# Experts' weights in pieces of 2 MB: two neighbouring ring slots filled by one transfer

**Profile.** The page is one execution under the profiler, slowest core; times in us unless marked ns, Lnnn a source line. Parts: engine busy times, 40 slices in busy tenths (PEclk is TensorE's granted clock), DMA queues, the critical chain, the costliest instruction groups (busy, mean ns, idle before and its releaser), DMA issues.

```text
span 1822.6 us, 26911 instructions
## 1 busy us (share of the span) xinstructions
PE 1668.0 (92%) x9786; PEld 954.6 (52%) x9787; DVE 717.2 (39%) x1763; ACT 363.1 (20%) x990; POOL 122.4 (7%) x160
## 2 busy tenths in 40 slices
PE   7998998899989999897889999999998999899987
PEld 6666776788878577665333333333333333333333
DVE  4664787677543322523323223232322222222223
ACT  2333534545222100311101010010101010101012
POOL 2000211122111000040000000000000000000000
PEclk8998999899999899998999999999999999999999
DMA  8872663553233543592999999999999999999995
GB/s 200 157 130 48 89 102 79 85 104 106 88 110 118 168 145 121 195 332 108 394 401 419 416 419 416 419 416 418 417 418 417 418 417 418 418 417 418 417 417 212
DMA packets 146249, 501.81 MB, mean 275 GB/s; under 512 B 10673, under 2 KB 72530, under 8 KB 113248
## 3 DMA queue, kind: packets, MB, share of 16 engines
q1 hardware_dynamic: 139298, 484.24, 73.6%
q0 software_dynamic: 2704, 9.70, 1.8%
q10 hardware_dynamic: 4177, 6.92, 1.2%
HBM read 492.25 MB, written 9.43 MB: 275 GB/s over the span
## 4 chain that ended last, share of the span: by engine, by line
PE 65%; DMA 11%; DVE 9%; SPq 8%; ACT 3%; issue 3%; ACTq 0%; DVEq 0%
PE bank L1126 14%; PE bank L570 12%; DMA ring<-in_moe_w 11%; PE bank L1142 9%; PE bank L641 9%; SPq L1296 4%; SPq L1299 4%; PE bank L662 3%; PE bank L806 1%; PE bank L901 1%; PE bank L863 1%; PE bank L899 1%; PE bank L1167 1%; DVE arena L1942 1%; DVE arena L1940 1%
## 5 line engine op out<-in xcount | busy, mean ns | idle before, releaser
L1126 PE MATMUL bank<-ring,arena 128*64 128x512 f32 x2048 | 470.6, 599 | 14.4 <-DMA ring<-in_moe_w 9.6
L1126 PEld LDWEIGHTS bank<-ring,arena 128*64 128x64 f32 x2048 | 139.0, 137 | 286.4 <-issue 221.9
L1142 PE MATMUL bank<-ring,arena 128*64 128x512 f32 x1024 | 249.4, 644 | 24.3 <-ACT arena L2454 24.3
L1987 DVE TENSOR_TENSOR xT<-xT,bank 128x288 f32<-128x288 f32 x256 | 99.5, 448 | 293.9 <-PE bank L1168 293.9
L641 PE MATMUL bank<-hT,ring 128*128 128x288 f32 x640 | 173.2, 414 | 1.4 <-ACT arena L2199 1.4
L1142 PEld LDWEIGHTS bank<-ring,arena 128*64 128x64 f32 x1024 | 78.2, 147 | 175.1 <-issue 172.2
L1983 DVE SCALAR_TENSOR_TENSOR arena<-bank,arena 128x512 bf16<-128x512 f32 x32 | 24.0, 751 | 294.2 <-ACT arena L2440 294.2
L2446 ACT ACTIVATE arena<-arena 128x512 f32<-128x512 f32 x32 | 20.2, 630 | 567.6 <-DVE arena L1938 567.6
L641 PEld LDWEIGHTS bank<-hT,ring 128*128 128x128 f32 x640 | 117.8, 194 | 28.4 <-issue 2.1
L570 PE MATMUL bank<-hT,ring 128*128 128x288 f32 x496 | 127.6, 414 | 0.0
L1573 DVE SCALAR_TENSOR_TENSOR SC<-arena,prm,SC 128x256 f32<-128x256 f32 x240 | 112.5, 532 | 1.1
(11 more groups left out here) (370 smaller groups left out, 1848.0 us busy)
## 6 DMA issues: line engine op xcount, KB each, us to landing
ring<-in_moe_w SPq DMA_DIRECT2D x384, 1024.0 KB, 19.8
ring<-in_w_in SPq DMA_DIRECT2D x32, 1024.0 KB, 11.3
ring<-in_xa_kv SPq DMA_DIRECT2D x8, 1024.0 KB, 5.7
ring<-in_cache_mem_k SPq DMA_DIRECT2D x8, 1024.0 KB, 4.9
ring<-in_cache_mem_v SPq DMA_DIRECT2D x8, 1024.0 KB, 4.9
ring<-in_state_gdn POOLq DMA_DIRECT2D x8, 512.0 KB, 6.1
out_state_s<-ring POOLq DMA_DIRECT2D x8, 512.0 KB, 4.5
ring<-in_conf_pw SPq DMA_DIRECT2D x4, 1024.0 KB, 5.1
```

The lines of the kernel that those rows point to most:

```text
L1126: last = mm(half_of(1 + q // 2, q % 2), x[:, k, :], ring[:, w_slot(k), 512 * q:512 * (q + 1)], start=False, stop=(k == KC - 1), skip_group ...
L1142: last = mm(half_of(b, n), act_T[:, f % 4, CAP * (f // 4):CAP * (f // 4 + 1)], ring[:, w_slot(KC + i), o:o + 512], start=(f == 0), stop=(f ...
L1987: tt(xT[:, c, :], xT[:, c, :], bank[SCATTER[c % 4]][:, 0:T], ALU.add).then_inc(scat_add, 1)
```

**Old kernel.**

| what | before |
|---|---|
| median of three runs | 1824.3 us |
| the profiled execution, and its span | 1824.34 us, 1822.6 us |
| TensorE busy, over the span | 1668.0 us (92%) |
| VectorE busy, ScalarE busy | 717.2 us (39%), 363.1 us (20%) |
| DMA engines' busy tenths, in each of the last 21 slices of 40 but the last | 9 |
| moved in those slices | 394 to 419 GB/s |
| experts' weight transfers | 384 of 1024 KB, median 19.8 us from issue to landing |
| granted TensorE clock, mean of the span | 0.965 of full speed |
| share of the chain that ended last | TensorE 65%, DMA 11%, VectorE 9%, SyncE's queue 8% |

**Reference program.**

```python
def moe(h, router_w, router_b, moe_w1, moe_b1, moe_w2, moe_b2):
    xt = h.reshape(-1, d)                                  # 288 x 1024
    logits = (xt @ router_w + router_b).astype(jnp.float32)
    top_v, top_i = lax.top_k(logits, TOP_K)                # 4 of 32
    gate = jax.nn.softmax(top_v, axis=-1)
    combine = jnp.sum(jax.nn.one_hot(top_i, N_EXPERTS) * gate[..., None], axis=1)
    for e in range(N_EXPERTS):                             # 32 experts
        hid = xt @ moe_w1[e] + moe_b1[e]                   # w1: 1024 x 2048, 8 MB
        act = clamped_swiglu(hid[:, :D_FF], hid[:, D_FF:])
        out = out + combine[:, e:e + 1] * (act @ moe_w2[e] + moe_b2[e])   # w2: 1024 x 1024, 4 MB
    return out
```

**Patch.** The 12 slots are taken as six pairs of neighbours. One transfer of 2 MB fills a pair, so that a partition's two slots lie next to each other and receive one run of 16 KB. For that the rows of w1 are dealt anew: partition p of pair i takes rows 256 i + 2 p and 256 i + 2 p + 1, which are neighbours in memory; of w2, partition p of half h takes the four rows 512 h + 4 p to 512 h + 4 p + 3. The token features that are multiplied with w1 are taken in the same order (every second column of the token tile, as the weights that the gather loads), and the activations for w2 likewise (every fourth column). SyncE issues 6 transfers for an expert and waits before each for both slots; TensorE waits once for two slots. The order of pairs begins with slots 6 and 7, so that slot 5 comes later. Besides, the second register of the overflow rounds is read only where there are such rounds.

```diff
-        EXPERT_SLOTS = list(MEM_SLOTS) + sorted([s_ for s_ in range(RING) if s_ not in MEM_SLOTS], key=lambda s_: LAST[s_])
+        PAIRS = [(6, 7)] + sorted([(s_, s_ + 1) for s_ in (0, 2, 4, 8, 10)],
+                                  key=lambda p_: max(LAST[s_] for s_ in p_ if LAST[s_] is not None))
...
         def w_slot(i):
-            return EXPERT_SLOTS[i]
+            return PAIRS[i // 2][i % 2]
...
             def w_wait(e, i):
-                pe.wait_ge(w_here[w_slot(i)], e * 16 + w_count(i))
+                if i % 2 == 0:
+                    pe.wait_ge(w_here[w_slot(i)], e * 16 + w_count(i))
...
-                            last = mm(bank[0][:, CAP * k:CAP * (k + 1)], part[:, t, P * k:P * (k + 1)], hot[:, t, 0:CAP],
+                            last = mm(bank[0][:, CAP * k:CAP * (k + 1)], part[:, t, 2 * P * (k // 2) + k % 2:2 * P * (k // 2 + 1):2],
+                                      hot[:, t, 0:CAP],
...
-                    last = tp(bank[3][:, P * j:P * (j + 1)], act_[:, P * j:P * (j + 1)], ident[:, :])
+                    last = tp(bank[3][:, P * j:P * (j + 1)], act_[:, j:512:4], ident[:, :])
...
-            w1 = d["moe_w1"][0].rearrange("e (k p) n -> p e k n", p=P)
-            w2 = d["moe_w2"][0].rearrange("e (k p) n -> p e k n", p=P)
+            w1 = d["moe_w1"][0].rearrange("e (i p r) n -> p e i r n", p=P, r=2)
+            w2 = d["moe_w2"][0].rearrange("e (h p k) n -> p e h k n", p=P, k=4)
 
             def expert_in(e, ready):
-                for i in range(EPI):
+                for i, (a, b) in enumerate(PAIRS):
                     ready(i)
-                    dst = ring[:, w_slot(i), :]
-                    if i < KC:
-                        sp.dma_start(dst, w1[:, e, i, :]).then_inc(w_here[w_slot(i)], 16)
+                    src = w1[:, e, i, :, :] if i < KC // 2 else w2[:, e, i - KC // 2, :, :]
+                    dst = ring[:, a:a + 2, :].rearrange("p a n -> p (a n)").rearrange("p (k n) -> p k n", k=src.shape[1])
+                    sp.dma_start(dst, src).then_inc(w_here[a], 16)
...
             with sp.Fori(1, E) as e:
-                expert_in(e, lambda i: sp.wait_ge(w_free, e * EPI - EPI + (i + 1)))
+                expert_in(e, lambda i: sp.wait_ge(w_free, e * EPI - EPI + (2 * i + 2)))
```

More of the change, by code:

```diff
@@ L469, in w_slot @@
         def w_slot(i):
-            return EXPERT_SLOTS[i]
+            return PAIRS[i // 2][i % 2]
         def w_count(i):
-            return 16 * (BASE[EXPERT_SLOTS[i]] + 1)
+            return 16 * (BASE[PAIRS[i // 2][0]] + 1)
         def flat3(ap):
@@ L478, in load_rounds, with rounds_so_far @@
         def load_rounds(eng, e):
-            return (eng.value_load(rounds[0:1, 0, bass.ds(e, 1)], min_val=0, max_val=(T - 1) // CAP),
-                    eng.value_load(rounds[0:1, 1, bass.ds(e, 1)], min_val=0, max_val=E * (T - 1) // CAP))
+            return eng.value_load(rounds[0:1, 0, bass.ds(e, 1)], min_val=0, max_val=(T - 1) // CAP)
+        def rounds_so_far(eng, e):
+            return eng.value_load(rounds[0:1, 1, bass.ds(e, 1)], min_val=0, max_val=E * (T - 1) // CAP)
         def bank_rows(eng, n, rows):
@@ L1170, in extra @@
             def extra(e, first):
-                n, r0 = load_rounds(pe, e)
+                n = load_rounds(pe, e)
                 with pe.If(n > 0):
+                    r0 = rounds_so_far(pe, e)
                     with pe.Fori(0, n) as j:
@@ L1287, in _, with first_ready @@
                 sp.dma_start(dst.rearrange("p (k n) -> p k n", k=src.shape[1]), src).then_inc(w_here[SLOT[n]], 16)
-            w1 = d["moe_w1"][0].rearrange("e (k p) n -> p e k n", p=P)
-            w2 = d["moe_w2"][0].rearrange("e (k p) n -> p e k n", p=P)
+            w1 = d["moe_w1"][0].rearrange("e (i p r) n -> p e i r n", p=P, r=2)
+            w2 = d["moe_w2"][0].rearrange("e (h p k) n -> p e h k n", p=P, k=4)
             def expert_in(e, ready):
-                for i in range(EPI):
+                for i, (a, b) in enumerate(PAIRS):
                     ready(i)
-                    dst = ring[:, w_slot(i), :]
-                    if i < KC:
-                        sp.dma_start(dst, w1[:, e, i, :]).then_inc(w_here[w_slot(i)], 16)
-                    else:
[L1298 to L1307, removed]
+                    src = w1[:, e, i, :, :] if i < KC // 2 else w2[:, e, i - KC // 2, :, :]
+                    dst = ring[:, a:a + 2, :].rearrange("p a n -> p (a n)").rearrange("p (k n) -> p k n", k=src.shape[1])
+                    sp.dma_start(dst, src).then_inc(w_here[a], 16)
+            def first_ready(i):
+                for s_ in PAIRS[i]:
+                    if s_ in MEM_SLOTS:
+                        sp.wait_ge(stores, 48)
+                        sp.wait_ge(xo_made, 2 * XH)
+                    else:
+                        sp.wait_ge(*piece_read(LAST[s_]))
             expert_in(0, first_ready)
             with sp.Fori(1, E) as e:
-                expert_in(e, lambda i: sp.wait_ge(w_free, e * EPI - EPI + (i + 1)))
+                expert_in(e, lambda i: sp.wait_ge(w_free, e * EPI - EPI + (2 * i + 2)))
             sp.wait_ge(y_dve, 1)
@@ L1944, in extra @@
             def extra(e, first):
-                n, r0 = load_rounds(dve, e)
+                n = load_rounds(dve, e)
                 with dve.If(n > 0):
+                    r0 = rounds_so_far(dve, e)
                     c0 = [0]
@@ L2428, in extra @@
             def extra(e, first):
-                n, r0 = load_rounds(act, e)
+                n = load_rounds(act, e)
                 with act.If(n > 0):
+                    r0 = rounds_so_far(act, e)
                     with act.Fori(0, n) as j:
```

**Effect.** Run time went down by 1.2%.

The changed kernel takes 1802.53 us (median of four runs, 1801.59 to 1805.14), against 1824.6 us for the kernel before (median of four runs): the ratio is 0.9881, with a 95% interval from 0.9854 to 0.9908. The profiled execution spans 1799.8 us, where the one before spanned 1822.6 us, so the traces differ by 22.8 us.

A forecast was written before the change was run, and what follows sets the result against it. The prediction took the DMA transfers to set the end of the expert stage: 26 us less over some 31 experts, against about 2.5 us and about 2 us lost, about 22 us less in sum, 1802 us, range 1785 to 1824.

The forecast's parts named there:

- The cost of a packet: Weight stream: each packet carries some 10 ns of fixed cost, so runs of 16 KB give about 612 ns, or 428 GB/s.
- The small bonus for half as many completions: Weight stream: half as many completions may add a little to 428 GB/s, say 430.
- about 0.8 us off each of 31 experts: Expert stage: an expert takes 29.3 us instead of 30.1, which over some 31 experts is 26 us less.
- this floor, 28.97 us: TensorE's own pace for an expert, said to lie only 0.3 us under the transfers' new 29.3 us.
- The charges of 4.5 us: Losses set against the gain: about 2.5 us for slot 5 filled later and about 2 us at the end.
- The 2.5 us for the later slot: Start of the expert stream: about 2.5 us lost, as slot 5 is no longer filled early.
- The 2 us for the work behind the last landing: End of the kernel: about 2 us lost, as twice as much work follows the last landing of weights.
- The strongest rival: Gather's 48 strided weight loads: 40 ns more each, some 31 us an expert, about 1850 us; slower by over 1%: 0.11.

**Why the prediction was right in its time, and where its sum was not.**

**The main cause is the longer runs, which lift the rate of the weight stream from 418 to 428 GB/s until it no longer holds TensorE up.** With transfers of 2 MB but the old runs of 8 and 4 KB the kernel took 1824.49 us at 418 GB/s, no different from before; with runs of 8 KB throughout and transfers of 1 MB it took 1815.82 us at 422 GB/s; with runs of 16 KB it takes 1802.53 us at 428 GB/s. The order is that of the runs, not that of the transfers.

**The cost of a packet was right.** The prediction read from the traffic of w1 and w2 that a packet costs some 10 ns of an engine's time beside its bytes, and forecast 428 GB/s for runs of 16 KB by that alone. Measured: per engine, a sixteenth of the rate, one run of 16 KB takes 611.8 ns at 428.5 GB/s, and two of 8 KB take 621.2 ns at 422, so a packet's fixed cost is 9.4 ns. With two thirds of the bytes in runs of 8 KB and one third in runs of 4 KB the same cost gives 417.8 GB/s, and the kernel before shows 418. The small bonus for half as many completions, up to 430, didn't come: with the completions halved and the runs kept, the rate stayed at 418 GB/s.

**The sum reached its total by terms that missed.** The prediction took about 0.8 us off each of 31 experts, 26 us in all, and charged 4.5 us for a later first transfer and a larger last one. The stream itself did give what was forecast: the last weights land at 1773.1 us instead of 1799.4, 26.3 us sooner. But the last expert's matmuls with w2 begin only 22.0 us sooner, and of that the experts gave 18.7 us (918.58 us between the first and the last expert's matmuls with w2 before, 899.84 us after). All but 0.5 us of it came from the last 15 experts, where 58 of the 60 waits of TensorE's weight loads for weights had been; the first 16 ran at TensorE's pace in both kernels and had nothing to gain from a faster stream. The step that failed is that the end follows the rate of the transfers also after the change. They need 29.4 us for an expert now and TensorE 29.06 us by the trace, but the weights are ahead of it at the start, and in 32 experts it doesn't use that lead up. It comes close: in the second expert the last weights land 10.8 us ahead of the matmuls with w2, in the last one 0.9 us. From the first expert to the last TensorE waits for no weights. With a twelfth of the weights left unloaded the changed kernel still needs 899.80 us for this stretch: TensorE's own chain is the limit, and a faster stream would give nothing more in this kernel. That chain holds waits for other engines too, 1.3 us for VectorE and 0.8 us for ScalarE in each expert, while the activations are made. The prediction had named this floor, 28.97 us, as lying just under the new pace of the transfers, but hadn't put it into the sum.

**The charges of 4.5 us came to nothing as they were meant.** The 2.5 us for the later slot had no place to show: the first expert's last weights land at 834 us in both kernels, and TensorE begins to multiply with w1 at 848.8 us (852.6 us before). Its matmuls with w2 begin 3.3 us earlier, not later, in the changed kernel. The 2 us for the work behind the last landing look as if they had come, as the end follows that landing by 26.7 us now and by 23.2 us before; but TensorE doesn't wait for it. With transfers of 2 MB and the old runs, where the transfers do set the pace, it is 23.7 us, so larger transfers cost some 0.5 us there. The 3.3 us at the start can't be put down to the change: the two kernels with a twelfth of the weights left out of all experts but the first reach the same point at 879.04 and 880.18 us, with the changed order of slots and the old one, while the two kernels with all weights are at 874.14 and 877.42 us. So the agreement of 1802 with 1802.53 us is luck in part: it is better than the single terms were.

**The strongest rival did not come true.** It was the gather of an expert's tokens, whose 48 weight loads now read every second element, and would have made 1850 us if each showed 40 ns more. The 48 loads take 1.46 us in both kernels. The Trainium skill bears on this in "TensorE: Matmul & The Clock Gate", section "Weight-path perf modes — Fast Weight Load (FWL) and DoubleRow": its fast path for loads of 128 weights that aren't float32 allows steps between the columns. With that rule the trace agrees: 98 ns is the median of a load before and after.

**What else was in the change gives nothing in sum.** With the transfers of the kernel before relieved of the same twelfth, it needs 898.63 us for the experts, a little less than the changed kernel's 899.80 us. The two sums hold small differences of opposite sign. The first two of these intervals take 60.7 us with the old order and 58.0 us with the changed one, and in them TensorE is idle for 1.83 and 2.31 us, against 1.46 us, without a cause that the profile shows; the later experts are about 0.1 us each slower in the changed kernel. No run separates the waits for 12 pieces from the second register and the order of slots, so nothing is shown for one of them alone.

On the size of transfers the Trainium skill, in "DMA: Bandwidth & Descriptors", section "Bandwidth", "Measured", has 78% of the peak for a transfer of 1 MB and 97% for one of 16 MB, with transfers issued from GpSimd. In this queue, where several transfers always wait, no rise is seen from 1 to 2 MB: 418 GB/s in both, with the same runs. The measurement decides here; between these sizes the bytes in one run count, and not those in one transfer.

**What to carry to other kernels.**

Where a stream of weights never lets the DMA engines idle, read its rate while packets of one size are in flight and again for another: the difference is the cost of a packet, and the gain of longer runs follows from it, here 1.5% from 8 to 16 KB. Then put the next limit into the sum, not beside it: the pace of the stretch in which the other engine was still ahead (here 29 us for an expert) is what remains when the stream is faster, and leaving a twelfth of the traffic out of the kernel before shows nearly the whole gain, 1805 us, without the change. Transfers of 2 MB instead of 1 MB with the same runs gave nothing here, where the queue is always full.

**What the runs showed of the hardware that was not expected.**

**A float32 weight load with a step of four elements costs more, a bfloat16 one with a step of two does not.** Turning the activations for w2 loads 128 float32 columns, now with a step of four elements. The line's own view (minimum, median and maximum of one in ns) for the kernel before:

```profile
L1133 PEld LDWEIGHTS bank<-ident,arena x128: 137/140/230, 876.1 to 1794.7; 128*128 128x128 f32 x128
```

And after:

```profile
L1139 PEld LDWEIGHTS bank<-ident,arena x128: 194/209/221, 872.7 to 1772.9; 128*128 128x128 f32 x128
```

A load takes 209 ns instead of 140, and the four turns 0.74 us instead of 0.65, on the path between the two products of every expert: 0.09 us each, some 3 us in all 32, as an estimate from these figures. With the old dealing and unstrided reads in the changed kernel the loads took 140 ns again. The gather's bfloat16 loads keep their 98 ns; type and step differ at once between the two cases, so it isn't shown which of them makes the difference.

**TensorE's own pace has two values.** In the changed kernel some experts take 28.2 us and others 29.9 us, as the chain of waits shows (start and length of the matmuls with w2):

```profile
1018.50 7.09 PE bank L1148 x32
...
1046.72 8.78 PE bank L1148 x32
...
1076.62 7.09 PE bank L1148 x32
```

The experts of 29.9 us begin their matmuls with w2 at half the clock, 1.2 instead of 2.4 GHz: from 1221.1 us on pairs of weight loads come every 0.85 us at first and every 0.43 us later, and the granted clock of that stretch, to 1229.9 us, is 0.81, while it is 1.00 in one of 28.2 us (1192.9 to 1200.0 us). Ahead of it TensorE had waited for VectorE and ScalarE to finish the activations; but it waits so in the experts of 28.2 us too, and what sends one expert to half the clock and not its neighbour isn't shown. With all experts at 28.2 us the floor would be about 0.85 us lower for an expert, as an estimate from the mean of the two paces.
